# Gates of merges 0 and 1 stepped between the low-rank products, their ring loads reordered, the low-rank inputs activated inside attention

## The edit

1. The order of TensorE's work: branch 0, then the 16 low-rank products for decay and `a` with two of the 16 steps of gate 0 after each pair of them; then the turns of the DeltaNet output with branch 1 in their middle; then four steps of gate 1, and the 8 products for `g` with one or two of the remaining steps of gate 1 after each. Gate 2 becomes an ordinary product. The work is the same in sum.
2. The stepped gates accumulate in bank 3, so the first of them waits for the last DeltaNet state update (`k_s`).
3. The ring's loads follow that order: gate 0, branch 0, w2 and a2, g2 (upper rows), gate 1, g2 (lower rows), where gate 0, branch 0, gate 1, w2 and a2, g2, g2 stood.
4. ScalarE does the tanh and the two sigmoids of the low-rank inputs after the silu in the 16th step of attention, no longer after the square root at the end of DeltaNet. Its evictions follow the new order, and it waits no more for the whole DeltaNet output before the low-rank evictions.
5. VectorE waits ahead of L1352 for the decay and `a` evictions only.

```diff
--- before.py
+++ after.py
@@ -138,12 +138,13 @@
 
 
 
-N_SMALL, N_QKV, N_QUP, N_KVUP, N_Z, N_RKV, N_FIRST, N_LORA = 0, 15, 39, 47, 51, 59, 83, 86
+N_SMALL, N_QKV, N_QUP, N_KVUP, N_Z, N_RKV, N_FIRST, N_LORA = 0, 15, 39, 47, 51, 59, 83, 85
 N_MERGE = 86
 N_OUT = N_MERGE + 72
 
 M_SMALL, M_QKV, M_QUP, M_KVUP, M_Z, M_RKV, M_FIRST, M_LORA = 0, 15, 39, 55, 75, 83, 107, 111
 M_MERGE = 131
+M_BRANCH0, M_LOW, M_GATE0, M_BRANCH1, M_G, M_GATE1 = M_FIRST, M_FIRST + 1, M_FIRST + 17, M_FIRST + 18, M_FIRST + 19, M_FIRST + 27
 M_OUT = M_MERGE + 96
 
 
@@ -157,10 +158,8 @@
         return M_KVUP + 5 * (n - N_KVUP) + 5
     if n < N_FIRST:
         return M_Z + n - N_Z + 1
-    if n < N_LORA:
-        return M_FIRST + (1, 4, 3)[n - N_FIRST]
-    if n < N_LORA + 3:
-        return M_LORA + (16 if n == N_LORA else 24)
+    if n < N_MERGE + 3:
+        return (M_GATE0, M_BRANCH1, M_GATE0 - 1, M_GATE1 - 1, M_GATE1, M_GATE1 - 1)[n - N_FIRST] + 1
     if n < N_OUT:
         pair, what = divmod(n - N_MERGE, 3)
         return M_MERGE + 4 * pair + (1, 4, 3)[what]
@@ -518,17 +517,28 @@
             for j in range(RKV_CHAIN + NC, 24):
                 rkv_block(pe, j)
 
-            merge_block(pe, 0)
+            merge_branch(pe, 0)
+            pe.wait_ge(r_lr, 1)
+            pe.wait_ge(k_s, NC)
+            pe.wait_ge(wld[N_LORA % 4], 16 * (N_LORA // 4 + 1) + 16)
+            for j in range(8):
+                for p, rows in ((slice(0, 64), 0), (slice(64, 128), 64)):
+                    m = M_LOW + 2 * j + rows // 64
+                    pe.wait_ge(pev, m - 1)
+                    pe.matmul(psum[m % 2][:, 0:T], ring[p, N_LORA % 4, 128 * j:128 * (j + 1)], LR[p, 0, PAD:TP],
+                              start=True, stop=True, tile_position=(rows, 0)).then_inc(pdone, 1)
+                gate_step(pe, 0, 2 * j)
+                mm = gate_step(pe, 0, 2 * j + 1)
+            mm.then_inc(pdone, 1)
             pe.wait_ge(k_n, 3)
             for g in range(4):
                 if g == 2:
-                    merge_gate(pe, 1)
+                    merge_branch(pe, 1)
                 if g >= 2:
                     pe.wait_ge(k_yd, g - 1)
                 for j in range(4):
                     mm = pe.transpose(psum[4 + g % 2][:, 128 * j:128 * j + 128], O[:, 2 * g + j // 2, j % 2, :], ident)
                 mm.then_inc(k_y, 1)
-            merge_branch(pe, 1)
 
         def act_gdn(act):
             act.drain().then_inc(s_silu, 1)
@@ -603,17 +613,9 @@
                 if c + 1 < NC:
                     keep(c + 1)
                 rkv_evac(act, RKV_CHAIN + c)
+            branch_evac(act, 0)
             act.wait_ge(k_n, 1)
             act.activation(stats[:, 40:56], stats[:, 24:40], ACT.Sqrt, scale=1.0 / 128, bias=con_("eps")).then_inc(k_nr, 1)
-            act.wait_ge(s_lr, 1)
-            act.activation(LR[0:64, 0, PAD:TP], LR[0:64, 0, PAD:TP], ACT.Tanh)
-            act.activation(LR[:, 1, PAD:TP], LR[:, 1, PAD:TP], ACT.Sigmoid)
-            act.activation(LR[0:32, 2, PAD:TP], LR[0:32, 2, PAD:TP], ACT.Sigmoid)
-            act.drain().then_inc(r_lr, 1)
-            for j in range(RKV_CHAIN + NC, 24):
-                rkv_evac(act, j)
-            for u in range(2):
-                merge_evac(act, u)
 
         def invert(v, A, U, tmp, z):
 
@@ -764,7 +766,7 @@
         H2 = view(A_RING + 8192, 2, D)
 
         STR = view(A_TAIL, 3, 8 * C)
-        GATE2_BANK = 3
+        STEPPED_BANK = 3
         r_lr, r_stg = sem("lora_inputs"), sem("rwkv_tokens_gathered")
         r_ksq, r_kss, r_krt = sem("kk_squared"), sem("kk_sums"), sem("kk_roots")
         r_bin, r_bs, r_bd = sem("bonus_inputs"), sem("bonus_sums"), sem("bonus_done")
@@ -845,11 +847,14 @@
                 load_w(n + 1, wb[:, :, 256 * pair:256 * pair + 256], 8, 256)
                 load_w(n + 2, win[:, :, gate + 128:gate + 256], 16, 128)
 
-            pair_loads(N_FIRST, 0, 0)
+            gate = IN0_GATE + D * BRANCHES[0]
+            load_w(N_FIRST, win[:, :, gate:gate + 128], 16, 128)
+            load_w(N_FIRST + 1, w_branch[BRANCHES[0]].rearrange("(k p) n -> p k n", p=128)[:, :, 0:256], 8, 256)
             load(N_LORA, w2, ring[0:64, N_LORA % 4, 0:BR])
             sp.dma_start(ring[64:128, N_LORA % 4, 0:BR], a2).then_inc(wld[N_LORA % 4], 16)
             load(N_LORA + 1, g2[0:128], ring[:, (N_LORA + 1) % 4, 0:BR])
-            load(N_LORA + 2, g2[128:160], ring[0:32, (N_LORA + 2) % 4, 0:BR])
+            load_w(N_LORA + 2, win[:, :, gate + 128:gate + 256], 16, 128)
+            load(N_LORA + 3, g2[128:160], ring[0:32, (N_LORA + 3) % 4, 0:BR])
 
             def last_load(n, src):
 
@@ -880,36 +885,21 @@
 
         def pe_rest(pe):
 
-            pe.wait_ge(r_lr, 1)
             n = N_LORA
-            pe.wait_ge(wld[n % 4], 16 * (n // 4 + 1) + 16)
-            m = M_LORA
-
-            def gate2_step(k):
-
-                at = merge_loads_at(2)
-                if k == 0:
-                    weights1(pe, at)
-                w = ring[:, at % 4, :].rearrange("p (k n) -> p k n", k=KT)
-                return pe.matmul(psum[GATE2_BANK][:, 0:SEQ], w[:, k, :], HT[:, k, META:T], start=k == 0, stop=k == KT - 1)
-
+            pe.wait_ge(pev, M_GATE0 + 1)
+            for k in range(4):
+                gate_step(pe, 1, k)
+            weights1(pe, n + 1)
+            weights1(pe, n + 3)
+            k = 4
             for j in range(8):
-                for p, rows in ((slice(0, 64), 0), (slice(64, 128), 64)):
-                    pe.wait_ge(pev, m - 1)
-                    pe.matmul(psum[m % 2][:, 0:T], ring[p, n % 4, 128 * j:128 * (j + 1)], LR[p, 0, PAD:TP],
-                              start=True, stop=True, tile_position=(rows, 0)).then_inc(pdone, 1)
-                    m += 1
-                gate2_step(j)
-            weights1(pe, n + 1)
-            weights1(pe, n + 2)
-            for j in range(8):
-                dense(pe, m, [(128, SEQ, ring[:, (n + 1) % 4, 128 * j:128 * (j + 1)], LR[:, 1, PAD + META:TP], True, False),
-                              (128, SEQ, ring[0:32, (n + 2) % 4, 128 * j:128 * (j + 1)], LR[0:32, 2, PAD + META:TP], False, True)])
-                m += 1
-                mm = gate2_step(8 + j)
+                dense(pe, M_G + j, [(128, SEQ, ring[:, (n + 1) % 4, 128 * j:128 * (j + 1)], LR[:, 1, PAD + META:TP], True, False),
+                                    (128, SEQ, ring[0:32, (n + 3) % 4, 128 * j:128 * (j + 1)], LR[0:32, 2, PAD + META:TP], False, True)])
+                for _ in range(2 if j % 2 else 1):
+                    mm = gate_step(pe, 1, k)
+                    k += 1
             mm.then_inc(pdone, 1)
-            merge_branch(pe, 2)
-            for u in range(3, U_SUMS):
+            for u in range(2, U_SUMS):
                 merge_block(pe, u)
 
             for i in range(8):
@@ -1094,27 +1084,43 @@
 
             eng.wait_ge(wld[n % 4], 16 * (n // 4 + 1) + (16 if n % 4 == N_LORA % 4 else 0))
 
-        def merge_loads_at(u):
-
-            return N_MERGE + 3 * (u // 2) if u >= 2 else N_FIRST
+        def gate_loads_at(u):
+
+            return N_MERGE + 3 * (u // 2) + 2 * (u % 2) if u >= 2 else N_FIRST + 4 * u
+
+        def branch_loads_at(u):
+
+            return N_MERGE + 3 * (u // 2) + 1 if u >= 2 else N_FIRST + 1
 
         def merge_products(u):
 
-            return M_MERGE + 2 * u if u >= 2 else M_FIRST + 2 * u
+            return M_MERGE + 2 * u if u >= 2 else (M_GATE0, M_GATE1)[u]
+
+        def branch_products(u):
+
+            return M_MERGE + 2 * u + 1 if u >= 2 else (M_BRANCH0, M_BRANCH1)[u]
+
+        def gate_step(pe, u, k):
+
+            n = gate_loads_at(u)
+            if k == 0:
+                weights1(pe, n)
+            w = ring[:, n % 4, :].rearrange("p (k n) -> p k n", k=KT)
+            return pe.matmul(psum[STEPPED_BANK][:, 0:SEQ], w[:, k, :], HT[:, k, META:T], start=k == 0, stop=k == KT - 1)
 
         def merge_gate(pe, u):
 
-            n = merge_loads_at(u) + 2 * (u % 2)
+            n = gate_loads_at(u)
             weights1(pe, n)
             wg = ring[:, n % 4, :].rearrange("p (k n) -> p k n", k=KT)
             dense(pe, merge_products(u), [(128, SEQ, wg[:, k, :], HT[:, k, META:T], k == 0, k == KT - 1) for k in range(KT)])
 
         def merge_branch(pe, u):
 
-            n, j = merge_loads_at(u) + 1, u % 2
+            n, j = branch_loads_at(u), u % 2
             weights1(pe, n)
             wb = ring[:, n % 4, :].rearrange("p (k n) -> p k n", k=8)
-            dense(pe, merge_products(u) + 1, [(128, SEQ, wb[:, k, 128 * j:128 * (j + 1)], Y[:, BRANCHES[u // 16], k, :], k == 0, k == 7)
+            dense(pe, branch_products(u), [(128, SEQ, wb[:, k, 128 * j:128 * (j + 1)], Y[:, BRANCHES[u // 16], k, :], k == 0, k == 7)
                                               for k in range(8)])
 
         def merge_block(pe, u):
@@ -1173,11 +1179,11 @@
 
             if u >= 2:
                 act.wait_ge(mg_done, u - 1)
```

(21 more changed lines are left out.)

## The program it belongs to

```python
def rwkv7_time_mix(xin, mu, w0, w2, a0, a2, g2, k_k, k_a, r_k, ln_w, ln_b):
    ...
    r, k, v, xw, xa, xg = _split(xm, (C, C, C, RWKV_DECAY_LORA, RWKV_A_LORA, RWKV_G_LORA))   # 64, 64, 160
    w_log = -jax.nn.softplus(-(w0 + jnp.tanh(xw) @ w2)) - 0.5
    decay = jnp.exp(-jnp.exp(w_log))
    a = jax.nn.sigmoid(a0 + xa @ a2)
    g = jax.nn.sigmoid(xg) @ g2
    ...
    kk = l2norm(heads(k * k_k))
    k = k * (1.0 + (a - 1.0) * k_a)

def hybrid_mixer(...):
    ...
    gate = jax.nn.sigmoid(gate_logits.astype(F32)).reshape(B, T, N_BRANCH, D_MODEL)
    merged = (gate[:, :, 0] * (y_a @ w_branch[0]).astype(F32)
              + gate[:, :, 1] * (y_b @ w_branch[1]).astype(F32)
              + gate[:, :, 2] * (y_c @ w_branch[2]).astype(F32))
    return (merged.astype(h.dtype) @ w_out).astype(h.dtype)
```

## Baseline

| What | Value |
|---|---|
| time, median of 3 runs | 2328.29 us (2328.10 to 2343.89) |
| profiled execution: its own time / span | 2357.28 us / 2355.5 us |
| granted TensorE clock, mean of the span | 0.925 |
| TensorE (PE) busy | 1970.9 us, 84% |
| VectorE (DVE) busy | 876.8 us, 37% |
| ScalarE (ACT) busy | 437.5 us, 19% |
| 655 to 686 us (end of the DeltaNet chain): PE busy, clock | 30.50 of 31 us, 1.00 |
| 700 to 714 us (turns, gate 1, branch 1): PE busy, clock | 14.00 of 14 us, 1.00 |
| 714 to 737 us (decay and `a` products): PE busy, clock | 18.82 of 23 us, 0.63 |
| 768 to 772 us (squares of keys): PE busy, clock | 2.59 of 4 us, 1.00 |

### Profiler output for the unedited kernel

The page is one execution under the profiler, slowest core; times in us unless marked ns, Lnnn a source line. Parts: engine busy times, 40 slices in busy tenths (PEclk is TensorE's granted clock), DMA queues, the critical chain, the costliest instruction groups (busy, mean ns, idle before and its releaser), DMA issues.

```text
span 2355.5 us, 41180 instructions
## 1 busy us (share of the span) xinstructions
PE 1970.9 (84%) x17382; PEld 1415.5 (60%) x17382; DVE 876.8 (37%) x1373; ACT 437.5 (19%) x870; POOL 169.8 (7%) x170
## 2 busy tenths in 40 slices
PE   7999999989999999989999988666666666666665
PEld 6999867768775788878899973222222222222222
DVE  5565553175235639221743443222222212222222
ACT  3100012530221300111334431101010101010101
POOL 0000000000001011211365100000000000000000
PEclk9999999999996999999999989888888888888887
DMA  6555443235331445623675869999999999999997
GB/s 188 139 165 174 124 135 105 74 92 152 100 90 51 148 129 161 164 74 109 175 225 164 293 241 389 421 422 422 422 422 422 422 422 422 422 422 422 422 422 295
DMA packets 357922, 592.66 MB, mean 252 GB/s; under 512 B 19040, under 2 KB 304224, under 8 KB 307600
## 3 DMA queue, kind: packets, MB, share of 16 engines
q1 hardware_dynamic: 334912, 566.17, 64.7%
q10 hardware_dynamic: 21616, 21.29, 2.7%
q0 software_dynamic: 1280, 3.54, 0.6%
HBM read 587.10 MB, written 3.87 MB: 251 GB/s over the span
## 4 chain that ended last, share of the span: by engine, by line
PE 57%; DMA 26%; SPq 11%; DVE 2%; issue 1%; ACT 1%; DVEq 1%; ACTq 0%
PE bank L2028 29%; DMA arena<-in_e_down 21%; SPq L1627 10%; PE bank L2050 10%; PE bank L1072 4%; DMA arena<-in_e_up 4%; PE bank L410 3%; SPq L1634 1%; PE bank L1737 1%; PE bank L1710 1%; DMA arena<-in_w_in 1%; PE bank L894 1%; PE bank L2062 1%; PE bank L1685 0%; PE bank L990 0%
## 5 line engine op out<-in xcount | busy, mean ns | idle before, releaser
L2028 PE MATMUL bank<-arena 128*128 128x256 f32 (+4 forms) x2592 | 599.8, 391 | 3.9 <-issue 3.9
L2028 PEld LDWEIGHTS bank<-arena 128*128 128x128 f32 (+2 forms) x2592 | 491.1, 192 | 101.4 <-issue 21.3
L1710 PE MATMUL bank<-arena 128*32 128x256 f32 x4096 | 324.1, 486 | 224.4 <-DMA arena<-in_e_up 224.4
L1710 PEld LDWEIGHTS bank<-arena 128*32 128x32 f32 x4096 | 164.1, 138 | 406.9 <-issue 226.9
L1924 DVE TENSOR_TENSOR arena<-arena,bank 128x512 f32<-128x512 f32 x264 | 169.7, 684 | 575.7 <-PE bank L1685 562.9
L2190 ACT ACTIVATE arena<-bank 128x256 f32<-128x256 f32 (+6 forms) x211 | 81.6, 387 | 853.2 <-PE bank L2028 569.2
L1737 PE MATMUL bank<-arena 128*32 128x512 f32 x1024 | 128.5, 623 | 65.6 <-DMA arena<-in_e_down 52.0
L2050 PE MATMUL bank<-tokens_upper,weights_upper 128*128 128x272 f32 (+2 forms) x592 | 171.8, 290 | 0.7 <-ACT arena L2190 0.7
L2050 PE MATMUL bank<-tokens_lower,weights_upper 128*128 128x272 f32 (+2 forms) x592 | 171.2, 289 | 0.0
L2050 PE MATMUL bank<-tokens_upper,weights_lower 128*128 128x272 f32 (+2 forms) x592 | 170.4, 288 | 0.0
L2028 PE MATMUL bank<-parts_at 128*128 128x256 f32 x1152 | 136.9, 281 | 3.7 <-issue 2.9
(11 more groups left out here) (383 smaller groups left out, 1820.2 us busy)
## 6 DMA issues: line engine op xcount, KB each, us to landing
arena<-in_e_gate SPq DMA_DIRECT2D x128, 1024.0 KB, 27.5
arena<-in_e_up SPq DMA_DIRECT2D x128, 1024.0 KB, 27.6
arena<-in_e_down SPq DMA_DIRECT2D x64, 2048.0 KB, 30.3
arena<-in_w_in SPq DMA_DIRECT2D x116, 1024.0 KB, 5.0
arena<-in_w_branch SPq DMA_DIRECT2D x24, 1024.0 KB, 5.3
arena<-in_w_out ACTq DMA_DIRECT2D x16, 1024.0 KB, 6.7
arena<-in_w_q_up SPq DMA_DIRECT2D x8, 576.0 KB, 3.9
arena<-in_w_kv_up SPq DMA_DIRECT2D x4, 1024.0 KB, 5.0
```

What stands on the lines that cost most here:

```text
L1710: mm = pe.matmul(psum[2][32 * q:32 * q + 32, 0:256], XGT[:, b, jj, 32 * m:32 * m + 32], w[:, k // 4, :, k % 4, 128 * q:128 * q + 128], sta ...
L2028: mm = pe.matmul(psum[m % 2][0:rows, 0:cols], lhs, rhs, start=first, stop=last)
```

## A guess before measuring

TensorE at half clock was taken to bound the changed stretch, with VectorE then limiting the gain to about 24 us; less about 1.6 us lost in attention, that made 22 us less, 2306 us, range 2301 to 2325.

## On the chip

The edit hardly moved the run time (-0.42%).

| | before | changed |
|---|---|---|
| median of 12 executions | 2335.84 us | 2323.82 us |
| lowest to highest | 2327.49 to 2343.89 us | 2321.87 to 2336.84 us |
| profiled execution: its own time / span | 2357.28 / 2355.5 us | 2330.68 / 2328.9 us |
| mean granted TensorE clock of that execution | 0.925 | 0.936 |

The ratio is 0.9958, with a 95% interval of 0.9941 to 0.9975: faster by 0.4%, about 10 us by the ratio and 12.0 by the two medians. The two profiled executions differ by 26.6 us, and so the profiles show more than twice the gain that the metric shows. The times of the kernel before also shifted: its median of three was 2328.29 us, and that of twelve is 2335.84.

A forecast was written before the change was run, and what follows sets the result against it.

The forecast's parts named there:

- the half clock: TensorE's clock of 0.50 from the gate 2 weight wait until branch 2 has run; expected to go if the clock stays up.
- The prices of the stages: TensorE's stretch before the squares: 16 us for decay, `a` and gate 0, 6 turns and branch 1, 15 `g` and gate 1, 11 unit 2.
- VectorE as the next limit: Before the squares of the keys: VectorE starts near 718.5, needs 26.3 us, and limits the gain to about 24 us.
- The loss in attention: In attention: ScalarE's 1.27 us of activations and perhaps two table loads, 3.8 us against 2.25 slack, lose about 1.6 us.
- The way to no gain: Low-rank stage or new two to three us wait for squares brings clock 0.50 for 45 us; with other losses, 2332 us.

## Afterwards

### Why the prediction was right about the changed stretch and wrong about the gain

**The main cause.** The change is 10 us faster (ratio 0.9958, interval 0.9941 to 0.9975) because TensorE no longer waits 4.2 to 4.5 us for a 1 MB block of gate weights in front of the first gate step among the low-rank products, and because its clock no longer falls to half (1.2 GHz) in and after that wait. With nothing but that one load issued earlier in the kernel before, the wait and the half clock vanished and the ratio was 0.9962 (0.9943 to 0.9981), with 51.9 us for the stretch from merge unit 0 to the squares of the keys; the whole change gave 52.3 us. With a wait of 4.16 us put into the changed kernel the clock fell again, and the ratio to the kernel before was 0.9996 (0.9978 to 1.0014). The kernel before, measured against itself, gave 1.0036, so none of these ratios should be trusted to better than some 0.3%; that the one load brings the gain rests on the traces and on medians of 2335.7 and 2328.0 us.

**Where the sum came from.** The prediction said 22 us less, 2306 us; the gain was 10 to 12 us. The measured 2323.82 us lies inside the stated range of 2301 to 2325, near its end, and that doesn't make the sum right: taken from the median of twelve (2335.84 us), 22 us less would be 2313.8. The prediction had read the stretch in one profile: 76.6 us, a wait of 4.17 us, and then a clock of 0.50 until branch 2 had run. Each of these readings is true of that execution. A second profile of the same kernel shows 61.0 us, a wait of 4.51 us, and half clock for 13 to 14 us instead of 48. 61.0 - 51.9 = 9.1 us is near what the timed comparison found for the one load (7.7 us by the medians, 8.9 by the ratio); 76.6 - 52.3 = 24.3 us is what the first profile promised.

The step that failed is the size of one term: the half clock was counted at its length in the profiled execution, about 20 us after the wait itself. In the second profile it cost 4.6 us (9.1 less the wait of 4.5), and the timed comparison leaves 3 to 5 us for it beside the wait. That most executions have the short dip is an inference from these times; only two executions of the kernel before were profiled.

**The warning was on the page.** The profiled execution had taken 2357.28 us, 29 us over the median of 2328.29 and 13 over the slowest of the three times. The missing 29 us had to be somewhere, and a stretch at half clock of 48 us was a candidate for most of them. It held about half: of the 28 us between the two profiles of this kernel 15.6 lie in the stretch, 3.9 ahead of it and 8.6 behind it. Among 47 further executions of the kernel before, 6 took 2351.6 to 2359.7 us at a mean clock of 0.925 to 0.928, as that one did, and 41 took 2326.9 to 2340.3 at 0.930 to 0.939. In the 36 timed executions of kernels without the wait (the changed one twice, and the one with the load moved) none took over 2339.95 us. A gain of 24 us can't be had from executions that do not lose it.

The Trainium skill, page "TensorE: Matmul & The Clock Gate", section "HAM oscillation — how this bites in real kernels", describes a wait for a DMA between bursts of matmuls that takes TensorE to the half clock, and charges half of the throttled time. On the first point the traces agree: the clock fell in the wait in both profiles of the kernel before. On the second, half of 48 us would be 24, and the first stretch exceeded the 51.9 us by 24.7 with the wait of 4.2 in it, so by that rule some 3.5 us too many are charged (24.7 less 4.2 is 20.5). The work does not take twice as long at half clock here: a pair of low-rank products with its gate step took 2.36 us at 0.50 and 1.3 to 1.7 us at 1.00.

**The prices of the stages were nearly right.** The forecast had decay, `a` and gate 0 at 16 us, turns and branch 1 at 6, `g` and gate 1 at 15, unit 2 at 11. The changed kernel took 14.9 (693.42 to 708.28), 5.6 (to 713.85), 17.0 (to 730.86) and 10.5 us (to 741.4): 48.0 us where 48 were forecast, with an error of 1.1 us in the first stage and one of 2.0 the other way in the third. The squares were expected at 744.5 to 745 from a start at 692.02, and came at 744.33 in the profile that starts at 692.01 and at 742.19 in the one that starts at 689.88.

**VectorE as the next limit was right.** It was expected to start on the RWKV inputs near 718.5 and started at 717.93 in the profile that begins at 692.01 (715.79 in the other), and TensorE waits 0.81 and 0.97 us for it at the squares in the two profiles. So a still shorter stage of TensorE alone would only lengthen that wait. With nothing but the one load moved VectorE started at 710.65 and had the input of the squares at 737.0, before TensorE came to them at 741.17; the stretch came out the same.

**The loss in attention did not come.** 1.6 us were put down for ScalarE's extra work there. It needed one table load and not two, since the tanh ran after the silu without one (L2266 in the changed kernel); 1.25 us of activations and 1.28 of a load ended 0.4 us past the old end of its wait, and TensorE's next step on the chain started at 461.43 us, where it had started at 461.38. The load isn't even an extra one: the kernel before had one at 461.43 (L536), for the next sigmoid, and the changed kernel has none there.

**The way to no gain.** It was said that the low-rank stage or the new wait for VectorE might bring the clock down once more. With 0.8 to 1.0 us of waiting at the squares the clock stayed at 1.00 in both profiles of the changed kernel.

What stays open: why the half clock lasts 13 to 14 us in one execution of the kernel before and 48 in another, with the same instructions after a wait of nearly the same length, and how often each happens. Whether the kind of product that follows the wait matters was not tried.

### What to carry to other kernels

Before a gain is priced from a stretch at half clock, compare the profiled execution's own time and mean clock with the timed ones, and profile the kernel a second time: what lies between them (29 us here) is not there to be gained in most executions, and a dip in the clock is the first suspect (15.6 of 28 us here). A short wait of TensorE can cost more than its length (4.5 us of wait cost 9.1 here), and the cure can be in the order of the loads: a block whose slot was free stood behind a small one whose slot was not. Time the kernel before against itself too: here that gave 1.0036, nearly as much as the gain. When several things are changed at once, try the smallest of them alone; here a load moved by one place gave as much as the new order of the products.

### What the runs showed of the hardware that was not expected

- Nearly the same wait in the same kernel (4.17 and 4.51 us) was followed by 48 us at a clock of 0.50 in one execution and by 13 to 14 us in another; behind a wait of 4.16 us in the changed kernel, followed by four whole gate steps, it was about 3.5 us (one execution).
- The clock need not fall within the wait: in the two profiles of the kernel before it fell 0.2 and 1.7 us before the end of the wait (719.9 and 714.8), in the changed kernel with a wait put in 0.6 us after it (717.5, with matmuls again from 716.94).
- The clock also came back in the midst of the low-rank products: in the second profile of the kernel before it rose at about 728 us, and the two matmuls of a gate step went from 1.22 to 0.70 us.
- A tanh after a silu needed no table load on ScalarE, while the sigmoid after it took one of 1.28 us.
